# A streaming-encoder trunk on eight cores: smaller tiles for scale and shift, gate tiles fetched earlier, log terms and masks in another order

**Trace summary.** One profiled execution on the slowest core, in us unless ns is written; L12 is line 12 of the kernel. 1 busy time (PEld: TensorE's weight loads), 2 busy tenths in 40 slices (PEclk: granted clock), 3 DMA queues, 4 the chain that ended last, 5 costly groups with the idle time before them and its releaser, 6 DMA issues.

```text
span 337.3 us, 4688 instructions; the slowest of 8 cores (331.2 to 337.3 us)
## 1 busy us (share of the span) xinstructions
PE 312.9 (93%) x1756; PEld 248.9 (74%) x1756; DVE 214.2 (64%) x444; ACT 172.8 (51%) x324; POOL 19.3 (6%) x17
## 2 busy tenths in 40 slices
PE   4968988799969999999999999999999999999992
PEld 4957766755738666777899877887778888888892
DVE  1363985738366879884647498656477446667734
ACT  2457626768335655644552675704544537545323
POOL 0000000000000000000000111100000000234131
PEclk9999999999996999999999999999999999999999
DMA  7999974417984299200163370055364365856003
GB/s 179 320 311 330 331 274 136 180 64 228 275 297 179 67 329 355 111 0 2 30 221 128 123 246 5 0 205 166 131 249 116 142 243 184 319 183 247 4 0 124
DMA packets 16554, 59.30 MB, mean 176 GB/s; under 512 B 1890, under 2 KB 2068, under 8 KB 16404
## 3 DMA queue, kind: packets, MB, share of 16 engines
q1 hardware_dynamic: 15972, 57.44, 50.2%
q10 hardware_dynamic: 560, 1.57, 1.7%
HBM read 57.95 MB, written 1.05 MB: 175 GB/s over the span
## 4 chain that ended last, share of the span: by engine, by line
PE 69%; DVE 11%; DMA 10%; ACT 3%; SPq 3%; issue 2%; DVEq 0%; ACTq 0%
PE bank L547 16%; PE bank L549 16%; PE bank L548 16%; PE bank L676 11%; DMA ada_shift<-in_ada_t 7%; DMA gate_tiles<-in_ada_t 3%; DVE ada_shift L1030 3%; SPq L434 2%; DVE w_lo L1194 1%; PE bank L784 1%; PE bank L658 1%; PE bank L575 1%; DVE wkz_lo L1047 1%; SPq L417 1%; PE bank L651 1%
## 5 line engine op out<-in xcount | busy, mean ns | idle before, releaser
L1194 DVE TENSOR_TENSOR w_lo<-w_raw,w_hi 128x1024 fp32r<-128x1024 f32 x52 | 63.5, 1255 | 28.6 <-ACT w_hi L1583 28.4
L1583 ACT ACTIVATE w_hi<-w_raw 128x1024 fp32r<-128x1024 f32 x52 | 52.5, 1052 | 3.3 <-DMA w_raw<-in_w_panels 3.3
L547 PE MATMUL bank<-w_hi,h_hi 128*128 128x512 f32 x112 | 44.9, 401 | 0.0
L549 PE MATMUL bank<-w_hi,h_lo 128*128 128x512 f32 x112 | 43.8, 391 | 0.0
L548 PE MATMUL bank<-w_lo,h_hi 128*128 128x512 f32 x112 | 43.7, 390 | 0.0
L676 PE MATMUL bank<-xr_raw,kd 128*128 128x512 f32 x64 | 28.8, 592 | 0.0
L547 PEld LDWEIGHTS bank<-w_hi,h_hi 128*128 128x128 f32 x112 | 21.0, 188 | 4.7 <-issue 0.7
L549 PEld LDWEIGHTS bank<-w_hi,h_lo 128*128 128x128 f32 x112 | 21.0, 188 | 4.5
L548 PEld LDWEIGHTS bank<-w_lo,h_hi 128*128 128x128 f32 x112 | 21.1, 188 | 4.0
L676 PEld LDWEIGHTS bank<-xr_raw,kd 128*128 128x128 f32 x64 | 11.6, 190 | 11.6 <-issue 11.5
L547 PE MATMUL bank<-h_hi,w_hi 128*128 128x256 f32 (+1 forms) x64 | 19.2, 300 | 0.0
(11 more groups left out here) (259 smaller groups left out, 692.7 us busy)
## 6 DMA issues: line engine op xcount, KB each, us to landing
w_raw<-in_w_panels SPq DMA_DIRECT2D x52, 512.0 KB, 4.9
xr_raw<-in_x_rows SPq DMA_DIRECT2D x12, 512.0 KB, 11.6
gate_tiles<-in_ada_t SPq DMA_DIRECT2D x8, 512.0 KB, 9.2
xt_raw<-in_x_cols SPq DMA_DIRECT2D x7, 512.0 KB, 9.6
ada_shift<-in_ada_t SPq DMA_DIRECT2D x3, 1024.0 KB, 17.6
ada_scale<-in_ada_t SPq DMA_DIRECT2D x2, 1024.0 KB, 16.5
xt_raw_more<-in_x_cols SPq DMA_DIRECT2D x3, 512.0 KB, 14.1
h_raw<-in_x_own SPq DMA_DIRECT2D x1, 1280.0 KB, 8.7
```

The source lines that it names most:

```text
L547: mm(o, a_hi, b_hi, start=start, stop=False)
L549: return mm(o, a_lo, b_hi, start=False, stop=stop)
L1194: V.tensor_tensor(w_lo[:, r], w_raw[:, r], w_hi[:, r].bitcast(F32), ALU.subtract).then_inc(w_ready, 1)
L1583: A(w_hi[:, q % RING], w_raw[:, q % RING], ACT.Copy).then_inc(w_hi_ready, 1)
```

**Timings so far.**

| | us |
|---|---|
| median of 3 runs | 338.05 |
| the three runs | 337.31, 338.05, 354.24 |
| the profiled execution | 339.12 |
| span of its slowest core (core 6) | 337.3 |
| span of its fastest core (core 1) | 331.2 |
| TensorE busy, core 6 | 312.9 |
| VectorE busy, core 6 | 214.2 |
| ScalarE busy, core 6 | 172.8 |
| moved by DMA, core 6 | 59.30 MB |

**Reference program.**

```python
mod = silu(c) @ ada_w + ada_b                  # shift, scale, gate: 1024 each
h = rms_norm(x, g_norm) * (1 + scale) + shift
proj = h @ w_in                                # q, k, v, gates of two branches, za, zm
ya = sliding_window_attention(...) * silu(ga)  # chunks of 64, window 128
log_alpha = log_sigmoid(za @ w_alpha + b_alpha) / 16
ob = gated_linear_attention(qb, kb, vb, log_alpha)
yb = rms_norm(ob, g_head) * silu(gb)
merged = sigmoid(zm_a) * (ya @ w_br_a) + sigmoid(zm_b) * (yb @ w_br_b)
out = rms_norm(x + gate * (merged @ w_out), final_g)
```

**Change tried.**

1. `ADA_TILES` becomes (0,1), (2,), (3,), (4,), (5,), (6,), (7,): two more transfers each for scale and shift. Scale tiles 2 and 3 are issued ahead of rows 1; the second half of `wkz_raw` ahead of tiles 4 to 7; shift tile 2 ahead of rows 4. The lists of ScalarE, TensorE and VectorE follow: scaled weights of tile 3 ahead of two squares, `key_shift` of column 2 ahead of block 4's turn, shift tile 2 summed ahead of the low key weights, shift tile 3 ahead of `rms_first`.
2. `gscale` of a tile is one instruction, `mod * g_norm + scale_rest`, with `scale_rest` = (1 + bias) * g_norm made once beforehand.
3. Gate tiles 0 to 3 are issued right behind block 9's columns, ahead of rows 8 and 9; tiles 4 and 5 in pass 4, tile 6 in pass 5, tile 7 in pass 6. Their sums: 0 and 1 before the passes, 2 and 3 in pass 4, 4 and 5 in pass 5, 6 in pass 6, 7 in pass 8.
4. The low part of `w_al` is made between the key reads of blocks 1 and 2, the masks after the low part of block 6's columns; TensorE waits for the masks ahead of block 7's keys instead of ahead of `za_transpose(0)`.
5. ScalarE does `log_terms(0)` and `low_rank_high(1)` ahead of `cols_high(7)`; VectorE does `low_rank(1)` and `log_decay(0)`, now with `rms_pair(2)` inside it, ahead of `cols_low(7)`.

```diff
--- before.py
+++ after.py
@@ -54,7 +54,7 @@
 LOW_RANK_AT = (0, 32, 64)
 SUMMED_FROM = 3
 LOW_RANK_ROWS = LOW_RANK_AT[2] + RANK + 1
-ADA_TILES = ((0, 1), (2, 3), (4, 5), (6,), (7,))
+ADA_TILES = ((0, 1), (2,), (3,), (4,), (5,), (6,), (7,))
 
 
 TABLES = dict(mod_b=24, norm_g=8, head_g=1, c=KB, ident=P, later=P, upto=P, suffix=P, chunks=2, dist=2 * WIN, valid=BLOCKS)
@@ -256,7 +256,7 @@
     later, upto, suffix = table["later"], table["upto"], table["suffix"]
 
     mod, gscale = cell(24), cell(8)
-    c_tanh, c_two = cell(KB), cell(KB)
+    c_tanh, c_two, scale_rest = cell(KB), cell(KB), cell(KB)
     shift, gate_col = mod[:, 0:8], mod[:, 16:24]
     sink8 = cell(8)
     maxs, nmax, esink, sums, rden = (cell(16).rearrange("p (u j) -> p u j", j=4) for _ in range(5))
@@ -453,11 +453,11 @@
             rows(0)
             sp.dma_start(wkz_raw[:, :4, :], wkz_in[:, :4, :]).then_inc(wkz_loaded[0], 16)
             ada(ada_scale, 1, scale_loaded, 1)
+            ada(ada_scale, 1, scale_loaded, 2)
             rows(1)
-            ada(ada_scale, 1, scale_loaded, 2)
             sp.dma_start(wkz_raw[:, 4:, :], wkz_in[:, 4:, :]).then_inc(wkz_loaded[1], 16)
-            ada(ada_scale, 1, scale_loaded, 3)
-            ada(ada_scale, 1, scale_loaded, 4)
+            for i in range(3, len(ADA_TILES)):
+                ada(ada_scale, 1, scale_loaded, i)
             rows(2)
             rows(3)
             ada(ada_shift, 0, shift_loaded, 0)
@@ -465,11 +465,10 @@
             for at, n in zip(LOW_RANK_AT, (RANK + 1, RANK, RANK + 1)):
                 sp.dma_start(w_al_raw[at:at + n, :], w_alpha[0:n, :]).then_inc(consts_loaded, 16)
             sp.dma_start(tables[:, TABLES_FIRST:], tables_in[:, TABLES_FIRST:]).then_inc(consts_loaded, 16)
+            ada(ada_shift, 0, shift_loaded, 1)
             rows(4)
-            ada(ada_shift, 0, shift_loaded, 1)
-            ada(ada_shift, 0, shift_loaded, 2)
-            ada(ada_shift, 0, shift_loaded, 3)
-            ada(ada_shift, 0, shift_loaded, 4)
+            for i in range(2, len(ADA_TILES)):
+                ada(ada_shift, 0, shift_loaded, i)
             rows(5)
             cols(6)
             cols(7)
@@ -479,6 +478,8 @@
             for s in range(PREFIX, BLOCKS):
                 rows(s)
             cols(9)
+            for j in range(4):
+                gate(j)
             rows(8)
             rows(9)
             sp.wait_ge(xr_squared, EARLY + 2 + TB)
@@ -489,7 +490,7 @@
                         cols(s)
                     if s < PREFIX:
                         rows(s)
-                for j in (2 * p - 6, 2 * p - 5):
+                for j in {4: (4, 5), 5: (6,), 6: (7,)}.get(p, ()):
                     gate(j)
                 for q in range(*{3: (0, 0), 4: (0, 0), 5: (0, 3), 6: (3, 6)}[p]):
                     quarter(q)
@@ -931,15 +932,14 @@
             block_turn(3)
             keys_plain(2, range(KB))
             keys_plain(3, range(KB))
-            key_shift((0, 1))
+            key_shift((0, 1, 2))
             block_turn(4)
             keys_plain(4, range(KB))
-            key_shift((2, 3, 4, 5))
+            key_shift((3, 4, 5))
             key_shift((6, 7))
             block_turn(5)
             keys_plain(5, range(2))
             pe.wait_ge(consts_loaded, 16 * CONSTS)
-            pe.wait_ge(masks_ready, 1)
             za_transpose(0)
             keys_plain(5, range(2, 5))
             decay_logits(0)
@@ -948,6 +948,7 @@
             keys(6, range(4))
             decay_logits(1)
             keys(6, range(4, KB))
+            pe.wait_ge(masks_ready, 1)
             keys(7, range(2))
             decay_sums(0)
             za_transpose(2)
@@ -1037,8 +1038,9 @@
                 for j in ADA_TILES[i]:
                     dot_c(ada_scale[:, j, :], 8 + j, scale_summed)
                 dve.wait_ge(scale_summed, k + n)
-                link(V.tensor_tensor(gscale[:, these], mod[:, 8 + k:8 + k + n], mod_col[:, 8 + k:8 + k + n], ALU.add))
-                V.scalar_tensor_tensor(gscale[:, these], gscale[:, these], 1.0, norm_col[:, these], ALU.add, ALU.mult).then_inc(gscale_ready, n)
+                for j in ADA_TILES[i]:
+                    V.scalar_tensor_tensor(gscale[:, j:j + 1], mod[:, 8 + j:9 + j], norm_col[:, j:j + 1], scale_rest[:, j:j + 1],
+                                           ALU.mult, ALU.add).then_inc(gscale_ready, 1)
 
             def key_weights_low(i):
 
@@ -1112,27 +1114,34 @@
             V.memset(ksum[:], 0.0)
             dve.wait_ge(tanh_c, 1)
             V.scalar_tensor_tensor(c_two, c_tanh, 1.0, c_col, ALU.add, ALU.mult).then_inc(c_two_ready, 1)
+            link(V.scalar_tensor_tensor(scale_rest, mod_col[:, 8:16], 1.0, norm_col, ALU.add, ALU.mult))
             dve.wait_ge(c_ready, 2)
             for i in range(len(ADA_TILES)):
                 scale_of(i)
             shift_of(0)
+            shift_of(1)
             for i in range(len(ADA_TILES)):
                 key_weights_low(i)
             dve.wait_ge(consts_loaded, 16 * CONSTS)
+            shift_of(2)
             rms_first()
-            shift_of(1)
-            dve.wait_ge(w_al_hi_ready, 1)
-            low = slice(LOW_RANK_AT[2], LOW_RANK_ROWS)
-            V.tensor_tensor(w_al[low, :], w_al_raw[low, :], w_al_hi[low, :].bitcast(F32), ALU.subtract).then_inc(w_al_ready, 1)
-            V.tensor_copy(later_r[:], later)
-            V.tensor_copy(upto_r[:], upto)
-            V.tensor_copy(suffix_r[:], suffix)
-            V.tensor_scalar(sink8, sink8, SINK_SCALE, None, ALU.mult)
-            V.tensor_scalar(half_g, half_g, 0.5, None, ALU.mult)
-            V.tensor_scalar(all_r[:], ones[:], 1.0 / 16.0, None, ALU.mult).then_inc(masks_ready, 1)
-            shift_of(2)
-            shift_of(3)
-            shift_of(4)
+            for i in range(3, len(ADA_TILES)):
+                shift_of(i)
+
+            def low_rank_weights_low():
+
+                dve.wait_ge(w_al_hi_ready, 1)
+                low = slice(LOW_RANK_AT[2], LOW_RANK_ROWS)
+                V.tensor_tensor(w_al[low, :], w_al_raw[low, :], w_al_hi[low, :].bitcast(F32), ALU.subtract).then_inc(w_al_ready, 1)
+
+            def masks():
+
+                V.tensor_copy(later_r[:], later)
+                V.tensor_copy(upto_r[:], upto)
+                V.tensor_copy(suffix_r[:], suffix)
+                V.tensor_scalar(sink8, sink8, SINK_SCALE, None, ALU.mult)
+                V.tensor_scalar(half_g, half_g, 0.5, None, ALU.mult)
+                V.tensor_scalar(all_r[:], ones[:], 1.0 / 16.0, None, ALU.mult).then_inc(masks_ready, 1)
 
             def keys_read(s):
                 dve.wait_ge(acc_full, s + 1)
@@ -1200,14 +1209,17 @@
             dve.wait_ge(kzrow_full, 1)
             V.tensor_copy(kz_row[:], z[:, :KZ]).then_inc(kzrow_ready, 1)
             dve.wait_ge(kzrow_ready, 1)
-            for s in range(4):
-                keys_read(s)
+            keys_read(0)
+            keys_read(1)
+            low_rank_weights_low()
+            keys_read(2)
+            keys_read(3)
             low_rank(0)
             cols_low(6)
+            masks()
+            low_rank(1)
+            log_decay(0, lambda: rms_pair(2))
             cols_low(7)
-            low_rank(1)
-            log_decay(0)
-            rms_pair(2)
             keys_read(4)
             keys_read(5)
             log_decay(1, lambda: weighted_keys(0))
@@ -1224,6 +1236,8 @@
             cols_low(9)
             weighted_keys(2)
             sum_so_far(2)
+            gate_sum(0)
+            gate_sum(1)
             for p in range(4, PAIRS + 1):
                 low_rank(p - 1)
                 if 2 * p + 2 < BLOCKS:
@@ -1235,10 +1249,8 @@
                 if p == OWN:
                     w_low(0)
                     w_low(1)
-                else:
-                    j = min(2 * p - 8, 6)
+                for j in {4: (2, 3), 5: (4, 5), 6: (6,), PAIRS: (7,)}.get(p, ()):
                     gate_sum(j)
-                    gate_sum(j + 1)
                 log_decay(p - 1, lambda: key_totals(p - 2))
                 if p < PAIRS:
                     keys_read(2 * p + 1)
@@ -1632,9 +1644,10 @@
             scaled_key_weights(0)
             block_copy(1)
             scaled_key_weights(1)
+            scaled_key_weights(2)
             square(0)
             square(1)
-            for i in range(2, len(ADA_TILES)):
+            for i in range(3, len(ADA_TILES)):
                 scaled_key_weights(i)
             block_copy(2)
             key_weights_high(0)
@@ -1653,9 +1666,9 @@
             seed_pair(2)
             low_rank_high(0)
             cols_high(6)
-            cols_high(7)
             log_terms(0)
             low_rank_high(1)
+            cols_high(7)
             log_decay_high(0)
             log_terms(1)
             weights(0)
```

More of the change, by code:

```diff
@@ L239, in build @@
     gates = (product, gate_b[:].rearrange("p (i k) n -> p i (k n)", i=TB))
-    small = place("small", [P, 280])
+    small = place("small", [P, 288])
```

(2 more changed lines are left out.)

**Estimate beforehand.** TensorE, busy 312.9 of 337.3 us on the slowest core, was taken as the bound. Savings of 5.0 + 0 + 0.8 + 0.9 from 339.1 gave 332.4; another core's 1.1 made 333.5, less 1.07: 332.4 us, range 329.8 to 335.3.

**Outcome.** Faster: a run takes 1.1% less time than it did.

The changed kernel takes 334.02 us (median of 4 runs, 333.35 to 334.66). The ratio to the kernel before is 0.9889, with a 95% interval of 0.9857 to 0.9921: about 3.8 us less than 338.0. In some executions of every kernel here, and in all those on the chip on which four of the experiments were run, the cores of one die show a lower clock and take some per cent longer, and the ratios leave these out. Forecast were 332.4 us, 5.6 us less. The direction and the range held; the gain was about two thirds of what was forecast. The profiled execution took 333.35 us; on the profile's scale the prediction had 333.5.

A forecast was written before the change was run, and what follows sets the result against it.

The forecast's parts named there:

- The middle: Between rms_rows and own_chunk_sums: early gate tiles remove core 6's wait and the slow clock behind it, saving 5.0 us.
- half of about 6 us: Cost given to core 6's stretch from 101 to 106 at 1.2 GHz, after TensorE stood 3.0 us.
- Less 1.07: Last step: profiled execution lay 1.07 us above the median, so 333.5 on the profile's scale became 332.4.
- rival B: Head gives nothing: late landings decide and the new wait eats all; 334.1 us, chance 0.13.
- Scale: Ahead of block 2's turn: split scale tiles move the wait from the weights to the rows; 0 us gained.
- Rival D: Split transfers cost in series, 4 us before block 2's rows; 336.4 us, chance 0.03.
- Shift: Last shift column ahead of block 5's turn comes 0.9 us earlier, of which TensorE gains 0.8.
- Log terms: Decay_logits(1) wait goes, a 1.7 us wait for block 7's low part replaces it; 0.9 us gained.
- The slowest core: With core 6 faster, one of eight cores' clocks falls near 61 and becomes slowest, costing 1.1 us net.
- rival A: No core's clock falls in the head; 331.3 us or less, to 330, chance 0.25.

The follow-up runs named there:

- The last experiment: Changed kernel plus three VectorE products in pass 4 whose results nothing uses; ratio to the kernel before 1.0036, 5.0 us above the changed kernel.
- the tile part alone: Kernel before with parts 1, 2 and 4 of the change only (smaller scale and shift tiles, later masks and low-rank weights); ratio 0.9997.
- the five others with the new order: Part 5 alone (0.9963); change without part 3 (0.9968); changed kernel again; change without parts 1, 2, 4 (0.9878); change plus three unused products (1.0036).
- gate part undone: Changed kernel with part 3 of the change (gate tiles fetched early, sums respread) reversed; ratio to the kernel before 0.9968.

**Why the prediction was right, and where it was off.**

**The middle.** The mechanism was right: the gate wait and the slow clock behind it are one item, the sums are hidden, nothing waits for rows 8 and 9, and core 6 goes from 95.4 to 90.2 us. The last experiment shows both terms apart: 3.2 us for the stand, 0.9 to 2.1 more for the clock. So the slow stretch costs 2.1 us and not "half of about 6 us"; 3.0 for the wait and 3.0 for the clock would not fit the 5.0 between the landmarks either. The term was mis-sized for the median, though: of all terms this is the one that was furthest off. I took its 5.0 from the one profiled execution. Timed by itself the gate part is worth 2.7 us, alone and when undone. In the profiles of other kernels with the old gate order the largest gate wait of one pass was 1.4, 2.0 and 3.0 us, and the core that lost most in the middle lost 1.5, 2.8 and 5.3.

**Profile and median.** "Less 1.07" is the same error seen from the other side. I carried the distance of the profiled execution from the median over to the other kernel. But 339.12 lay above the three executions that the ratio uses, 337.31 to 338.05, and part of the 5.0 us may well be the reason for it; that part could not be won in the median. The sum on the profile's scale, 333.5, met 333.35; the median is 0.67 above its profile, not 1.07 below. These two make 1.7 us, and the miss is 1.6.

**Term by term.** Forecast were 5.0 + 0 + 0.8 + 0.9, less 1.1 for another core: 5.6 us. The parts by themselves measured 2.7 for the gates, nothing for scale and shift, 1.3 for the log terms, and nothing was lost to another core's clock near 61: 4.0. The differences, -2.3 - 0.8 + 0.4 + 1.1, make the miss of 1.6 us, so two errors were partly paid back by two others. The time, 334.02, is also that of rival B, but not for B's reason: the head did give what the log part is worth.

**Scale.** 0 gained, as forecast, but on core 6 not by the way that I gave. The wait did not move from the weights to block 2's rows: TensorE still stood 1.92 us for the weights and then 0.36 for the rows (2.28 and 0.55 before). VectorE had waited 1.54 us for the next scale tile, which it could sum only from 23.48 on. On cores 0, 1, 3 and 5 the rows did set the turn, with waits of 0.7 to 1.5 us. Block 2's turn is at 27.4 to 28.9 on the eight cores. Rival D did not show: with the tile part alone it came at 27.6 to 28.8, in the kernel before at 26.7 to 29.4. By the Trainium skill (DMA: Bandwidth & Descriptors, "Anatomy of one DMA") a transfer costs about 2 us beside its bytes, a figure measured there on transfers issued by GpSimd, where here SP issues them. As an estimate from that figure, paid in series the two splits ahead of these rows would have made the turn 4 us later, and the trace does not agree.

**Shift.** Forecast 0.8, measured none: 0.9997 alone, and no gain with it beside the other parts. (The first pair is summed from 33.54; 36.10 is where the low key weights start behind it.) On core 6 the last column came at 48.56 instead of 49.75 (timeline of TensorE, the row that answers to the earlier trace rows):

```profile
48.56 0.72 PE L613 MATMUL bank<-wkz_raw,small 128*128 128x272 f32 x2 [0.61 <-DVE small L1058]
```

That is 1.19 us sooner, but 0.81 of it was there at block 2's turn already (27.64 against 28.45), so 0.4 was won, and TensorE still waits 0.61. VectorE's side was forecast well: counted from the first pair's sums, the last column is 0.9 us earlier (33.54 to 49.54 before, 33.24 to 48.34 now). It doesn't last: over eight cores block 5's turn comes no sooner with smaller tiles than without. I had bounded this term at 0 to 0.9; 0 it was.

**Log terms.** The new wait came where it was forecast, at 60.55 instead of 61.0, 1.45 us long instead of 1.7:

```profile
60.55 0.36 PE L548 MATMUL bank<-wkz_hi,xt_hi_more 128*128 128x272 f32 x1 [1.45 <-DVE xt_lo_more L1074]
```

From block 5's turn to rms_rows core 6 takes 28.9 us instead of 30.0; forecast 0.9, gained 1.1 (1.3 in the time of the part alone). What the prediction overlooked is that the new order also took away the fall of the clock near 61.

**The slowest core.** I expected one core's clock to fall near 61 and 1.1 us for it, since the new wait was to be as long as the old. This step failed: rival A's condition held instead. No core's clock fell there in this execution or in the five others with the new order that are counted above, and the fall had cost 0.8 us (30.8 against 30.0), not 1.1. Core 2's clock did fall earlier, before 32. The slowest core, core 5, lost elsewhere: it passed rms_rows at 78.7, where core 6 passed at 78.0, and stood 0.8 us for la_lo in the passes, 0.5 of it for block 10's late columns. Core 6 itself took 329.8 us, where the sum has 337.3 - 6.7 = 330.6. It was 0.8 better than forecast, and the slowest core lay 1.8 above it instead of 1.1. The two misses nearly cancel, so the agreement of 333.5 with 333.35 is partly luck.

**What to carry to other kernels.**

Where the metric is the slowest of several cores, compare the cores by landmarks first: one common stretch in which they differ can be worth more than a wait that all share (here 2.7 us against 1.3). Size it from several executions, not from one, and never carry the distance between a profile and the median over to another kernel, as the item that is removed may be its cause. A tile that arrives sooner is worth nothing if the next thing in the consumer's list, be it the next tile or the next rows, waits for bytes behind it in the same queue. And look at what a shorter wait does to the clock behind it, as well as at its length.

**What the runs showed of the hardware.**

The same stand of 3.1 us on eight cores gave three outcomes: no fall of the granted clock (2 cores), a short one (4 cores), about 6 us at 1.2 GHz (2 cores). One of 1.9 us was followed by a fall too: in the kernel with the gate part undone core 2 stood that long (95 to 100) and then showed this in its windows:

```profile
95.00:100.00 5.00, 3.09 (x9) 1.32 (x8) 4.92 (x10) 2.62 (x4) 0.00 (x0) 1.00 0.81 267
100.00:105.00 5.00, 5.00 (x30) 4.91 (x29) 4.12 (x14) 2.33 (x6) 0.00 (x0) 0.66 0.69 277
```

Core 5 of the same execution stood 2.0 us and kept 1.00. Counted over the ten profiles that come from chips on which a ratio could be had:

| TensorE stood | ahead of | clock fell behind it |
|---|---|---|
| 2.8 to 3.1 us | decay_sums(3) | on 9 of 11 cores |
| 1.9 to 2.0 us | decay_sums(3) | on 1 of 2 |
| 1.1 to 1.7 us | decay_sums(3) | on none of 14 |
| 1.8 us | decay_logits(1), old order | on 7 of 24 |
| 1.4 to 1.5 us | block 7's first keys, new order | on none of 48 |

So a stand of 2 to 3 us costs itself on some cores and itself and 0.9 to 2.1 us more on others; with eight cores of which most fall, the slowest one pays. What decides between the outcomes no run here shows.
